# Attention taken by halves of the heads, with parts of the neighbouring projections run between its tasks

**Profile.** One profiled execution on the slowest core, in us unless ns is written; L12 is line 12 of the kernel. 1 busy time (PEld: TensorE's weight loads), 2 busy tenths in 40 slices (PEclk: granted clock), 3 DMA queues, 4 the chain that ended last, 5 costly groups with the idle time before them and its releaser, 6 DMA issues.

```text
span 1431.4 us, 20706 instructions
## 1 busy us (share of the span) xinstructions
PE 1412.6 (99%) x6780; PEld 1173.4 (82%) x6780; DVE 867.8 (61%) x1177; ACT 756.5 (53%) x1280; POOL 90.5 (6%) x115
## 2 busy tenths in 40 slices
PE   8999999989999999999999999999999999999999
PEld 6888878778888888888888988888888888888887
DVE  5555566768555575555655666555668756576654
ACT  6444464666444464444556664444555465565553
POOL 2011110012111000000010000000013000000000
PEclk9999999999999999999999999999999999999999
DMA  8977747325655647556473146656574513555551
GB/s 274 266 216 218 224 137 245 109 60 163 202 185 186 203 145 221 185 185 202 132 251 113 34 133 223 189 190 203 164 235 147 181 56 104 163 190 183 183 184 51
DMA packets 190086, 248.26 MB, mean 173 GB/s; under 512 B 15210, under 2 KB 128117, under 8 KB 189904
## 3 DMA queue, kind: packets, MB, share of 16 engines
q1 hardware_dynamic: 187936, 241.30, 53.6%
q0 software_dynamic: 1984, 6.21, 1.9%
q10 hardware_dynamic: 112, 0.05, 0.0%
HBM read 246.33 MB, written 1.17 MB: 173 GB/s over the span
## 4 chain that ended last, share of the span: by engine, by line
PE 95%; DVE 3%; ACT 1%; issue 1%; DMA 0%; SPq 0%; POOL 0%; ACTq 0%; DVEq 0%
PE ps L278 25%; PE ps L276 25%; PE ps L277 24%; PE ps L900 2%; PE ps L313 2%; PE ps L306 2%; PE ps L303 2%; PE ps L936 2%; PE ps L682 1%; PE ps L365 1%; PE ps L925 1%; PE ps L367 1%; PE ps L366 1%; PE ps L328 1%; PE ps L1102 1%; DVE wlo L269 1%
## 5 line engine op out<-in xcount | busy, mean ns | idle before, releaser
L269 DVE TENSOR_TENSOR wlo<-raw,whi 128x1024 fp32r<-128x1024 f32 x450 | 549.6, 1232 | 374.3 <-ACT whi L261 374.0
L261 ACT CAST whi<-raw 128x1024 fp32r<-128x1024 f32 x450 | 468.8, 1051 | 342.2 <-PE ps L278 327.6
L276 PE MATMUL ps<-whi,xhi 128*128 128x512 f32 x1176 | 459.4, 391 | 0.0
L278 PE MATMUL ps<-whi,xlo 128*128 128x512 f32 x1176 | 457.7, 389 | 0.0
L277 PE MATMUL ps<-wlo,xhi 128*128 128x512 f32 x1176 | 457.5, 389 | 0.0
L278 PEld LDWEIGHTS ps<-whi,xlo 128*128 128x128 f32 x1176 | 220.7, 188 | 46.0
L277 PEld LDWEIGHTS ps<-wlo,xhi 128*128 128x128 f32 x1176 | 220.8, 188 | 45.5
L276 PEld LDWEIGHTS ps<-whi,xhi 128*128 128x128 f32 x1176 | 220.8, 188 | 45.5
L276 PE MATMUL ps<-whi,thi 128*128 128x512 f32 x384 | 153.8, 401 | 0.0
L278 PE MATMUL ps<-whi,tlo 128*128 128x512 f32 x384 | 150.2, 391 | 0.0
L277 PE MATMUL ps<-wlo,thi 128*128 128x512 f32 x384 | 149.8, 390 | 0.0
(11 more groups left out here) (203 smaller groups left out, 1309.5 us busy)
## 6 DMA issues: line engine op xcount, KB each, us to landing
raw<-in_ffn_wg_dram SPq DMA_DIRECT2D x176, 256.0 KB, 2.9
raw<-in_ffn_wu_dram SPq DMA_DIRECT2D x176, 256.0 KB, 3.1
raw<-in_ffn_wd_dram SPq DMA_DIRECT2D x176, 256.0 KB, 3.0
raw<-in_w_ffn_up_dram SPq DMA_DIRECT2D x88, 256.0 KB, 3.6
raw<-in_w_in_dram SPq DMA_DIRECT2D x80, 256.0 KB, 3.1
raw<-in_diff_w_in_dram SPq DMA_DIRECT2D x48, 256.0 KB, 3.2
raw<-in_na_w_in_dram SPq DMA_DIRECT2D x48, 256.0 KB, 3.3
raw<-in_w_ffn_down_dram SPq DMA_DIRECT2D x44, 256.0 KB, 3.3
```

The costliest lines, as they stand in the source:

```text
L261: nc.scalar.copy(whi[:, s], raw[:, s]).then_inc(s_hi, 1)
L269: nc.vector.tensor_tensor(wlo[:, s], raw[:, s], whi[:, s].bitcast(F32), ALU.subtract).then_inc(s_lo, 1)
L276: nc.tensor.matmul(outs[t], ahi[:, c], whi[:, s, i], start=start, stop=False)
L278: last = nc.tensor.matmul(outs[t], alo[:, c], whi[:, s, i], start=False, stop=stop)
```

**Starting point.**

- median of three (lowest to highest): 1433.0 us (1431.5 to 1433.5)
- the profiled execution's own time: 1433.22 us
- its span: 1431.4 us
- TensorE products (PE), busy: 1412.6 us, 99%
- VectorE (DVE), busy: 867.8 us, 61%
- ScalarE (ACT), busy: 756.5 us, 53%
- chain that ended last: TensorE 95%, VectorE 3%, ScalarE 1%
- DMA: 248 MB, mean 173 GB/s

**Computes.**

```python
def _diff_attention(h, w_in, w_out, lam_vecs, subln_g, layer_idx):
    q, k, v = jnp.split(h @ w_in, 3, axis=-1)          # 8 heads of 2 x 64
    ...
        p = jax.nn.softmax(sc, axis=-1)
        a = (p[:, :, 0] - lam * p[:, :, 1]).astype(v.dtype)
        return jnp.einsum('bhqs,bshe->bqhe', a, v)
    o = _rmsnorm(o, subln_g) * (1.0 - lam_init)
    return o.reshape(b, s, nh * 2 * dh) @ w_out
...
# neighbourhood attention: 16 heads, a position bias, softmax, then o @ w_out
...
def second_block(...):
        o_a = merge_heads(moba_attention(qa, ka, va))     # causal, 8 heads
        ...
        o_b = merge_heads(forgetting_attention(qb, kb, vb, log_f))  # causal, 8 heads
        br_a = jnp.einsum('bse,ed->bsd', o_a, w_branch_moba[l])
        br_b = jnp.einsum('bse,ed->bsd', o_b, w_branch_fox[l])
        gates = jax.nn.sigmoid(g_logit...)
        merged = gates[:, :, 0] * br_a + gates[:, :, 1] * br_b
        x = x + jnp.einsum('bsd,de->bse', merged, w_out[l])
```

**Patch.**

- Tasks go by pairs of heads, with the two query tiles inside, so that the first half of the heads is done for both tiles after eight tasks. The V products of the first half go to banks Y and Y+2, of the second half to Z+2 and Z+3; the turned probabilities go to Y+1 and Y+3. The waits on transposed keys and on V become partial.
- Three of the four units of the last V chunk (third block: of the last gate chunk) are issued between the first tasks instead of mostly ahead of them.
- The output of the first half of the heads is normalised, turned and split while the second half is in work; the first units of the output projection run at steps 16 to 18 of the task loop and behind it. The second half of the output is turned between two later units. The filler products between the turned tiles are not there any more. Projection weights of the first four k tiles are loaded as column halves.
- In the third block the two branches are merged with the gates by column halves, and the output projection follows by halves too.
- The causal mask is added by VectorE in PSUM ahead of the maximum, instead of by TensorE.

```diff
 
-        def xt_pe(pe, r, src, reverse=False, base=Z):
-
-
-            if base == Y:
-                pe.wait_ge(s_src, 4 * r)
+        def turn_out(pe, r, src, half, base, step, reverse=False):
+
             for t in range(NT):
-                if t:
-                    keep_warm(pe, 6, ps[:, base + 3, P:2 * P])
-                for k in range(KT):
-                    if k % 4 == 0:
-                        pe.wait_ge(s_src, 4 * (r - 1) + 2 * t + k // 4 + 1)
-                    o = ps[:, base + k // 2, (k % 2) * S + t * P:(k % 2) * S + (t + 1) * P]
-                    a = src[:, t, k * P:(k + 1) * P]
+                pe.wait_ge(s_src, 4 * (r - 1) + 2 * half + t + 1)
+                for k in range(UP):
+                    o = ps[:, base + step * t, k * P:(k + 1) * P]
+                    a = src[:, t, (UP * half + k) * P:(UP * half + k + 1) * P]
                     ins = nc.tensor.matmul(o, a, flip, start=True, stop=True) if reverse else nc.tensor.transpose(o, a, ident)
-                    if t == NT - 1 and k % 2 == 1:
-                        ins.then_inc(s_tr, 1)
+                ins.then_inc(s_tr, 1)
 
         def split_act(act, r, gain, t, b):
 
...
+        def part_unit(pe, n0, r, u, half, banks, ii=(0, 1), stop=False):
+
+
+            pe.wait_ge(s_lo, RING + n0 + u + 1)
+            pe.wait_ge(s_xl, XB[r] + 2 * half + 2)
+            j, s = u % 2, slot(n0 + u)
+            for i in ii:
+                k = UP * half + 2 * j + i
+                last = mm3([ps[:, b] for b in banks], xhi[:, k], xlo[:, k], s, i, j == 0 and i == 0, stop and j == 1 and i == 1)
+            if ii[-1] == 1:
+                last.then_inc(s_used, 1)
+
+        def end_rows(pe, n0, r, nr):
+
+            pe.wait_ge(s_xl, XB[r] + 4)
+            row_unit(pe, n0 + 4, 0, xhi[:, 4], xlo[:, 4], Y, False, False)
+            held_rows(pe, [(n0 + j, xhi[:, j], xlo[:, j], None) for j in (5, 6, 7)], Y, nr)
...
-        TASKS = [(p, t) for t in range(NT) for p in range(8)]
+        TASKS = [(p, t) for p in range(8) for t in range(NT)]
...
+        def pv_bank(half, t):
+            return Z + 2 + t if half else Y + 2 * t
...
-            pe.wait_ge(s_qta, 4 * (m + 1))
-            pe.wait_ge(s_ktv, 4 * (m + 1))
-            pe.wait_ge(s_kta, 4 * (m + 1))
...
+                if i % 4 == 0:
+                    pe.wait_ge(s_ktv, 4 * m + p // 2 + 1)
+                    pe.wait_ge(s_kta, 4 * m + p // 2 + 1)
...
-                        ins = nc.tensor.matmul(o, cL[:, t * P:(t + 1) * P], cR[:, 2 * (p - 4) + c, 0:w], start=False, stop=True)
-                    if kind == "b2":
-                        ins = nc.tensor.matmul(ps[:, Z + i % 2, c * S + t * P:c * S + (t + 1) * P], identr, causr,
-                                               start=False, stop=True, skip_group_check=True)
+                        ins = nc.tensor.matmul(o, cL[:, t * P:(t + 1) * P], cR[2 * (p - 4) + c][:, 0:w], start=False, stop=True)
...
-                        ins = nc.tensor.transpose(ps[:, Z + 2 + i % 2, (2 * c + st) * P:(2 * c + st + 1) * P],
+                        ins = nc.tensor.transpose(ps[:, Y + 1 + 2 * (i % 2), (2 * c + st) * P:(2 * c + st + 1) * P],
...
+                if i == 8:
+                    pe.wait_ge(s_qa, 6 * m + 6)
+                    pe.wait_ge(s_qv, 6 * m + 6)
+                    if kind == "b2":
+                        pe.wait_ge(s_g, 8)
...
-                        ins = nc.tensor.matmul(ps[:, Y + 2 * t + p // 4, (p % 4) * P + c * w:(p % 4) * P + (c + 1) * w],
+                        ins = nc.tensor.matmul(ps[:, pv_bank(p // 4, t), (p % 4) * P + c * w:(p % 4) * P + (c + 1) * w],
...
                     dve.wait_ge(s_sc, b + i + 1)
+                    if kind == "b2":
+                        own = ps[:, Z + i % 2].rearrange("p (c k) -> p c k", c=2)[:, :, t * P:(t + 1) * P]
+                        steps.done(nc.vector.tensor_tensor(own, own, caus.unsqueeze(1).broadcast_to([P, 2, P]), ALU.add))
                     sc = ps[:, Z + i % 2].rearrange("p (c k) -> p c k", c=2)[:, :, 0:w]
...
+            def merged(half):
+
+                for t in range(NT):
+                    idx, c = 2 * half + t, slice(half * 512, (half + 1) * 512)
+                    dve.wait_ge(s_used, used(n["brb"] + 2 * half + 1))
+                    if idx >= 2:
+                        dve.wait_ge(s_src, 36 + idx - 1)
+                    steps.done(nc.vector.tensor_tensor(sqa[:, t * 512:(t + 1) * 512], gates[:, t, D + c.start:D + c.stop],
+                                                       ps[:, (Z if half else Z + 2) + t], ALU.mult))
+                    nc.vector.tensor_tensor(osb[:, t, c], osb[:, t, c], sqa[:, t * 512:(t + 1) * 512], ALU.add).then_inc(s_src, 1)
...
                 qk_turn(pe, m, kind, 0)
-                chunk_pe(pe, m, n0, 5, range(2))
+                chunk_pe(pe, m, n0, 5, range(1))
                 qk_turn(pe, m, kind, 1)
-                chunk_pe(pe, m, n0, 5, range(2, 3))
+                no, xr = n0 + 24, r + 1
 
                 def between(i):
-                    if i == 2:
-                        chunk_pe(pe, m, n0, 5, range(3, UP))
+                    if i == 1:
+                        chunk_pe(pe, m, n0, 5, range(1, 2))
+                    if i in (3, 5, 7, 9):
+                        last_chunk_half(pe, n0 + UP * 5 + (i + 1) // 4 + 1, (i + 1) // 4 + 1, (i - 3) // 2 % 2)
+                    if kind == "diff":
+                        if i == 15:
+                            turn_out(pe, xr, o_sb, 0, Y, 2)
+                        if i == 18:
+                            part_unit(pe, no, xr, 0, 0, (Y, Y + 2))
+                    else:
+                        if i == 13:
+                            turn_out(pe, xr, o_sb, 0, Y, 2, True)
+                        if i in (16, 17):
+                            part_unit(pe, no, xr, 0, 0, (Y, Y + 2), (i - 16,))
+                        if i == 18:
+                            part_unit(pe, no, xr, 1, 0, (Y, Y + 2))
                 return between
 
+            def last_chunk_half(pe, n0, j, i):
+                s = slot(n0)
+                pe.wait_ge(s_lo, RING + n0 + 1)
+                last = mm3([ps[:, Z + 2], ps[:, Z + 3]], xhi[:, 2 * j + i], xlo[:, 2 * j + i], s, i, False, j == UP - 1 and i == 1)
+                if i == 1:
+                    last.then_inc(s_used, 1)
+
             attn_pe(pe, 0, "diff", qkv_pe(0, n["qkv0"], 1, "diff"))
-            xt_pe(pe, 2, o_sb)
-            proj_pe(pe, n["out0"], 2, 8, Y, nr=3)
+            part_unit(pe, n["out0"], 2, 1, 0, (Y, Y + 2))
+            part_unit(pe, n["out0"], 2, 2, 0, (Y + 1, Y + 3))
+            turn_out(pe, 2, o_sb, 1, Z, 1)
+            part_unit(pe, n["out0"], 2, 3, 0, (Y + 1, Y + 3))
+            end_rows(pe, n["out0"], 2, 3)
             ffn_pe(pe, 1, n["f1"], 3, 4)
             ffn_pe(pe, 2, n["f2"], 4, 5)
             attn_pe(pe, 1, "na", qkv_pe(1, n["qkv1"], 5, "na"))
-            xt_pe(pe, 6, o_sb, reverse=True)
-            proj_pe(pe, n["out1"], 6, 8, Y, nr=7)
+            part_unit(pe, n["out1"], 6, 2, 0, (Y + 1, Y + 3))
+            turn_out(pe, 6, o_sb, 1, Z, 1, True)
+            part_unit(pe, n["out1"], 6, 3, 0, (Y + 1, Y + 3))
+            end_rows(pe, n["out1"], 6, 7)
             ffn_pe(pe, 3, n["f3"], 7, 8)
             n0, ng = n["qkv2"], n["gates"]
...
-            gate_pe(3, range(3))
+            gate_pe(3, range(1))
 
             def between_pe(i):
-                if i == 2:
-                    gate_pe(3, range(3, UP))
+                if i in (1, 2, 4):
+                    gate_pe(3, range((i + 2) // 2, (i + 2) // 2 + 1))
+                if i == 13:
+                    turn_out(pe, 9, o_sb, 0, Y, 2)
+                if i in (16, 17):
+                    part_unit(pe, n["bra"], 9, 0, 0, (Y, Y + 2), (i - 16,))
+                if i == 18:
+                    part_unit(pe, n["bra"], 9, 1, 0, (Y, Y + 2), stop=True)
             attn_pe(pe, 2, "b2", between_pe)
-            xt_pe(pe, 9, o_sb, base=Y)
-            proj_pe(pe, n["bra"], 9, 4, Z, 0, early=False)
-            pe.wait_ge(s_xl, XB[9] + 4)
-            proj_pe(pe, n["brb"], 9, 4, Y, 4)
-            xt_pe(pe, 10, osb)
-            proj_pe(pe, n["out2"], 10, 8, Y, nr=11)
+            part_unit(pe, n["bra"], 9, 2, 0, (Y + 1, Y + 3))
+            turn_out(pe, 9, o_sb, 1, Z, 1)
+            part_unit(pe, n["bra"], 9, 3, 0, (Y + 1, Y + 3), stop=True)
+            for u in range(2):
+                part_unit(pe, n["brb"], 9, u, 1, (Z + 2, Z + 3), stop=True)
+            part_unit(pe, n["brb"], 9, 2, 1, (Z, Z + 1))
+            turn_out(pe, 10, osb, 0, Y, 2)
+            part_unit(pe, n["brb"], 9, 3, 1, (Z, Z + 1), stop=True)
+            for u in range(2):
+                part_unit(pe, n["out2"], 10, u, 0, (Y + 1, Y + 3))
+            turn_out(pe, 10, osb, 1, Z + 2, 1)
+            for u in range(2, 4):
+                part_unit(pe, n["out2"], 10, u, 0, (Y, Y + 2))
+            end_rows(pe, n["out2"], 10, 11)
```

(145 more changed lines are left out.)

118 lines of the change are left out of this document (51 added, 67 removed).

**Forecast.** TensorE, or the loop from scores over VectorE and ScalarE back to it, was taken to hold the kernel; 4.5 + 1.4 + 6.9 + 4 - 4, about 13 us, less 0.5 for new waits, gave 1420.5 us, range 1413 to 1429.

**Outcome.** About level: a run takes 0.2% less time than it did.

| | before | after |
|---|---|---|
| median, 13 executions each | 1431.89 us (1431.29 to 1433.45) | 1429.61 us (1428.21 to 1430.13) |
| ratio | | 0.998, 95% interval 0.9971 to 0.9988 |
| the profiled execution's own time, and its span | 1433.22, 1431.4 us | 1428.45, 1426.5 us |

The change gains 2.3 us, a sixth of a per cent, where 12 to 13 us were forecast. At 1.000 the kernel before takes 1431.3 to 1431.9 us and the changed one 1428.2 to 1429.0 us, about 2.9 us less (span 1429.6 against 1426.5 us). The profiled execution of before (clock 0.998) was of the other group: its span of 1431.4 us is 1.8 us above the 1429.6 us of full clock. So the two traces differ by 4.9 us, of which about 1.8 us is clock.

The account below looks back on a forecast made before the run.

Parts of the forecast that it names:

- New waits: Whole change: new waits were charged with 0.5 us, taken off a gain of about 13 us.
- the case against it: Attention loops: units inserted ahead of scores starve VectorE and ScalarE, mask and halved merge add waits; about 1438 us, slower 0.06.
- First attention: Differential attention: moved units fill part of 6.5 us of TensorE idle time; 4.5 us gained, dropped filler products included.
- Second attention: Neighbourhood attention: 12 filler products between turned output blocks go, a gain of 1.4 us; TensorE idles only 0.35 us.
- Third stage: In and behind masked attention: fillers 2.3 and 1.4 us, idle time 2.2 us, lost clock perhaps 1 us; 6.9 us gained.
- The mask: Masked attention: 32 mask products leave TensorE, at most 8 us at 0.25 us each, counted as 4 us gained.
- The longer loop: Masked attention: VectorE's 16 mask additions lengthen the loop of two score banks; 4 us charged, including the merge waiting in halves.

**Why the prediction was wrong.**

The forecast was 1420.5 us, faster by about 12 us; the measured time is 1429.6 us, faster by 2.3 us. The direction was right, and the size was off by a factor of five. The main cause is three kinds of waits of TensorE that the change itself makes, at the seams where one kind of work of an attention stage passes into the next. The first scores wait 1.5 us for turned keys in two attentions. The turning of the half output waits 1.63, 0.83 and 0.69 us for VectorE and blocks the scores behind it. And the stage after the last projection waits 1.7 us for h, the sum to which each block adds its output. The kernel with these places mended, and nothing else touched, took 1420.7 us, 8 us less than the changed one at the same clock: one weight unit put back ahead of the first scores, the turning one step later, and two units instead of three held back at the end of the last projection.

Step by step:

- New waits, of any kind, were charged with 0.5 us. This is the step that failed: they are about 8 us. The code of the change showed each of them. It leaves no unit behind the turning of the keys; it puts the turning ahead of the scores, on an engine where the scores then stood behind it; and it holds three units at the end while VectorE's list still has the sixth weight part ahead of its additions. The prediction told of inserted units that starve the other engines, but only as the case against it, with a chance of 0.06 for slower.
- First attention, 4.5 us expected from filled holes and dropped filler products. It got 0.6 us slower. That TensorE had 6.5 us of holes was right, but they hardly got smaller: TensorE's waits inside the tasks went from 5.1 to 4.5 us, while VectorE's waits for scores went from 2.6 to 8.4 us. The units moved into the tasks had covered the copy of the turned keys before. Moving a unit out of a place uncovers what it covered: with one unit put back ahead of the first scores this stage was 1.4 us shorter, although a wait of 0.97 us opened inside the tasks. And the turning of the half output, one step too early, cost 1.75 us here. Even with both mended the stage is only 2.5 us shorter than before the change, so the 4.5 us were too much in any case.
- Second attention, 1.4 us expected from the fillers (products that only keep TensorE busy between two turned tiles), which did go (1.34 us). It got 1.5 us slower, by the 1.5 us wait for keys and the 0.8 us wait of the turning. The prediction read rightly that TensorE idles only 0.35 us in this attention, so there was no wait to gain; it should have concluded that a new wait there counts nearly in full. With both mended it is 0.5 us shorter than before.
- Third stage, 6.9 us expected from idle time (2.2 us), fillers (3.7 us) and clock (1 us). It got 6.9 us shorter in the traces, but the agreement is luck. About 1.8 us of it is clock that the profiled execution of before had lost (span 1431.4 against 1429.6 us), which most of its executions don't lose. The fillers did go (3.6 us, drawn out in part by the lower clock). The idle time did not: the waits went from 2.1 to 2.8 us. What made up for it is scores, forget terms and mask, which hold TensorE 3.5 us less, most of it by the mask, and the turning of outputs, which takes 1.3 us less.
- The mask: 4 us of products against 4 us of a longer loop and later merging, so nothing in all. It is worth more: with the mask products put back on TensorE the kernel was 1.3 us slower at the same clock and this stage 1.5 us longer. The products took about 2.6 us of TensorE, not 4. The term was read from the start of one product to the start of the next, 0.25 us, and two such products cost 0.13 us together where they were left out of the kernel before. The longer loop was overcharged more: leaving the products out exposed 1.1 us of waits, and TensorE shows none for the merge.

That the kernel with all three places mended took 1420.7 us, nearly the time that was forecast, doesn't make the other terms right. Against the trace of before, its three stages are 2.5, 0.5 and 9.6 us shorter (1.8 us of the last is clock), where 4.5, 1.4 and 6.9 us were expected; and the forecast was taken from a median of 1433.0 us, 1.6 us above the full-clock time of the kernel before.

The busy share of TensorE doesn't help here: it went from 1412.6 to 1404.3 us, 8.3 us less, while the span in the same two traces fell by 4.9 us. The Trainium skill (Perfetto Trace Analysis, Identifying the Most-Contended Engine) says that matmul occupancy is no good measure of the distance to the roofline; in this case it is no measure of the gain either.

What is not settled: the products with weights take 0.6, 0.8 and 1.2 us longer in the three stages of the changed kernel than before, in the same number. The change cuts units into more pieces, so more of them start behind short products: 8, 8 and 12 before, 13, 15 and 19 after. Such a first product is 0.32 or 0.42 us from the next instead of 0.23 us, and that makes 0.4, 0.6 and 0.8 us of the difference by the traces. Whether it is a real cost, or the short product ahead is drawn too short by as much, no run shows. No run changes only the order of the tasks or only the fillers either, so what each of these brings is read from the traces and not isolated. Nor is it settled what of the 3.7 us that TensorE still waits for VectorE in the first attention, with the three places mended, could be won.

**What to carry to other kernels.**

Work that is moved to fill a hole has covered something where it stood: look up what became ready under it, before counting the hole as a gain. Look also at the engine that TensorE waits for in the hole: here VectorE waited 8.4 us for scores instead of 2.6 us, once TensorE had other work between its tasks. On an engine that works in order, put an inserted instruction behind the step that feeds the other engines, or one step later than it can first run. One step of delay for the turning of the half output was worth 3.7 us here, over three attentions. A release that comes from held-back work must not stand in another engine's list ahead of what the next stage waits for.

**What the hardware showed that was not expected.**

A dip of the clock inside some executions. TensorE in the profiled execution of before, in short windows (busy, then the granted clock):

```profile
1179.00:1181.00 2.00, 0.98 (x9) 1.00 0.00 0
1181.00:1183.00 2.00, 2.00 (x11) 0.52 0.00 0
1183.00:1186.00 3.00, 2.89 (x20) 0.75 0.00 0
1186.00:1190.00 4.00, 4.00 (x18) 1.00 0.00 0
```

TensorE idled for 1.02 us behind the last task. Then the granted clock fell from 2.4 to 1.2 GHz, its lower level: a mean of 0.52 over two microseconds and of 0.75 over the next three, while turnings and fillers ran. The executions of before with a mean clock of 1.000 took 1431.4 us and most others 1433.0 us. The fillers, there to keep the engine busy, ran in the dip itself (12 of them in 2.47 us, against 1.50 us in the second attention). The kernel before with the mask moved to VectorE has the dip in its trace too, at the same place and behind an idle stretch of the same 1.02 us:

```profile
1181.00:1183.00 2.00, 2.00 (x11) 0.50 0.00 0
```

No trace here shows the kernel before at full clock, so what sets the dip off in some executions and not in others stays open. The changed kernel, without fillers, also has both groups, 1.5 us apart, so the fillers can't be said to decide it; where its dip lies, no trace here shows.

Start to start is not the cost of a product when kinds alternate. A float32 score product of 256 columns (two records in the trace) in a row of its like takes 0.43 us to the next. It was drawn only 0.30 us ahead of a float32r mask product. The Trainium skill (FP8 and Floating Point Precision, TensorE Precision Notes) says that true FP32 takes four passes; the 0.43 us of 256 columns against the 0.23 us of 512 float32r columns, per column 3.7 times as long, fits that.
